# PSUM banks chosen by last use, norm passes spread over more places, and two residual blocks on VectorE in a two-layer decoder trunk

### Which function is being tuned?

```python
x = _layernorm(x, ln_in_g, ln_in_b)
for l in range(DEPTH):                                   # DEPTH = 2
    h = einsum('bsd,dc->bsc', x, w_in[l]) + b_in[l]      # 1024 -> 4864 columns
    q, k, v, g_a, u_b, v_b, g_b, r_a, r_b = _split_cols(h)
    y_a = _swa_sinks(q, k, v, sinks[l]) * silu(g_a)      # window 128, 8 query and 2 key heads of 64
    y_b = _chunked_sgu(gelu(u_b), gelu(v_b), vn_g[l], vn_b[l], w_s[l], b_s[l]) * silu(g_b)
    merged = sigmoid(r_a) * (y_a @ p_a[l]) + sigmoid(r_b) * (y_b @ p_b[l])
    out = merged @ w_out[l] + b_out[l]
    x = _layernorm(ALPHA * x + out, ln_g[l], ln_b[l])
```

### What does the change do?

A bank is now taken as the one of its pool whose last recorded reader or writer stands earliest in the program, over all pools, in place of a counter for each pool. The sgu products get a pool G of their own, banks 5, 6 and 7. In the out region the norm passes of blocks 0 and 1 are issued behind block 2 in place of block 3; those of blocks 2 and 3 are split into the bf16 pass and the residual pass and hang on four hooks. In layer 0 the gain and bias of residual block 2 go from GpSimd behind ("pb", 4) to VectorE behind ("q", 0), and those of block 3, on VectorE already, from ("q", 0) to ("q", 1).

```diff
@@ -234,14 +234,14 @@
     BX, BO, BT = 5, 6, 7
     psX = ps[BX][:].bitcast(BF16)
     psP = ps[BT][:].bitcast(BF16)
-    POOLS = {"A": [0, 1, 2], "S": [3, 4, 5], "W": [0, 1, 2, 3, 4]}
-    bank_ctr = {}
+    POOLS = {"A": [0, 1, 2], "S": [3, 4, 5], "G": [5, 6, 7], "W": [0, 1, 2, 3, 4]}
 
     def next_bank(pool):
-        lst = POOLS[pool]
-        c = bank_ctr.get(pool, 0)
-        bank_ctr[pool] = c + 1
-        return lst[c % len(lst)]
+
+        def last(b):
+            ops = list(P.readers.get(("ps", b), ())) + [P.last_w[k] for k in (("ps", b),) if k in P.last_w]
+            return max([o.idx for o in ops], default=-1)
+        return min(POOLS[pool], key=last)
 
     def mm(out, lhsT, rhs, start, stop, reads, writes):
         P.add("pe", lambda e: e.matmul(out, lhsT, rhs, start=start, stop=stop), reads, writes)
@@ -540,9 +540,11 @@
         last = l == 1
         MT = tuple(("tRb", m) for m in range(8))
         so = [acquire(l, S_WO), acquire(l, S_WO + 1, 1)]
-        def second(j):
+        def to_bf(j):
             if not last:
                 ln_apply("p", j, xbf[:, j, :], ("xbf", j), xres[:, buf, j, :], ("xres", buf, j))
+
+        def second(j):
             ln_apply("p", j, xres[:, buf, j, :], ("xres", buf, j), xres[:, buf, j, :], ("xres", buf, j))
 
         for j in range(4):
@@ -559,14 +561,15 @@
             if j % 2 == 1:
                 ln_rstd("p", j - 1, 4.0 * EPS)
             run_hooks(hooks, ("out", j))
-            if j == 3:
+            if j == 2:
                 ln_bias("p", 0)
-                second(0)
-                second(1)
+                for i in range(2):
+                    to_bf(i)
+                    second(i)
         release(2)
         hook(hooks, ("vb", 2), lambda: ln_bias("p", 2))
-        hook(hooks, ("vb", 3), lambda: second(2))
-        hook(hooks, ("u", 1), lambda: second(3))
+        for i, (k, f) in enumerate(((("vb", 3), to_bf), (("u", 0), second), (("u", 2), to_bf), (("gb", 0), second))):
+            hook(hooks, k, (lambda f, j: lambda: f(j))(f, 2 + i // 2))
 
     def third_hooks(s, hooks, at=(("out", 0), ("out", 1), ("out", 2), ("out", 3)),
                     to=(("vb", 0), ("vb", 1), ("vb", 2), ("u", 0))):
@@ -675,8 +678,8 @@
             if s > 0:
                 hook(hooks, ("r", 4 + j), (lambda j: lambda: load(j))(j))
             hook(hooks, (("r", 15), ("pb", 1), ("pb", 3), ("pb", 5))[j], (lambda j: lambda: app(j))(j))
-            hook(hooks, (("r", 15), ("pb", 1), ("pb", 4), ("q", 0))[j],
-                 (lambda j: lambda: ln_gb(buf, j, 0, "pool" if j < 3 else "dve"))(j))
+            hook(hooks, (("r", 15), ("pb", 1), ("q", 0), ("q", 1))[j],
+                 (lambda j: lambda: ln_gb(buf, j, 0, "pool" if j < 2 else "dve"))(j))
 
     def region_mid(s, hooks):
         t, l = stages[s]
@@ -716,7 +719,7 @@
         release()
 
         def sgu(g):
-            b = next_bank("S")
+            b = next_bank("G")
             for j in range(4):
                 mm(ps[b][:, j * 128:(j + 1) * 128], vnh[:, j, g * 128:(g + 1) * 128], wT_bf[l][:, g, :], True, True,
                    (("vnh", j), ("wT", l)), (("ps", b),))
```

### What does the profiler show before the change?

One profiled execution on the slowest core, in us unless ns is written; L12 is line 12 of the kernel. 1 busy time (PEld: TensorE's weight loads), 2 busy tenths in 40 slices (PEclk: granted clock), 3 DMA queues, 4 the chain that ended last, 5 costly groups with the idle time before them and its releaser, 6 DMA issues.

```text
span 3854.4 us, 61376 instructions; the slowest of 8 cores (3842.1 to 3854.4 us)
## 1 busy us (share of the span) xinstructions
PE 3430.1 (89%) x17968; PEld 1607.3 (42%) x18320; DVE 2364.1 (61%) x5087; ACT 1839.9 (48%) x4091; POOL 1306.7 (34%) x1194
## 2 busy tenths in 40 slices
PE   3662999999999999999999999999999999999996
PEld 1231444444444444444444444444444444444442
DVE  2441666666666666666666666666666666666666
ACT  3431545554444554444455444446544545554442
POOL 0130422434334332245224343334233441334442
PEclk8885999999999999999999999999999999999998
DMA  7799543443444434544435434535345443445342
GB/s 225 240 175 152 161 150 140 170 170 140 148 172 149 158 136 149 186 148 148 148 134 173 176 129 152 174 128 175 132 163 169 160 148 137 142 175 186 116 147 88
DMA packets 103046, 603.97 MB, mean 157 GB/s; under 512 B 11810, under 2 KB 12066, under 8 KB 49060
## 3 DMA queue, kind: packets, MB, share of 16 engines
q1 hardware_dynamic: 101380, 585.68, 44.1%
q0 software_dynamic: 768, 14.16, 3.2%
q10 hardware_dynamic: 576, 0.20, 0.0%
HBM read 566.44 MB, written 61.87 MB: 163 GB/s over the span
## 4 chain that ended last, share of the span: by engine, by line
PE 77%; ACT 7%; issue 4%; DMA 4%; DVE 4%; POOL 2%; another core or an unknown queue 2%; SPq 0%; DVEq 0%; ACTq 0%; POOLq 0%
PE ps L247 73%; ACT Pq L775 2%; POOL Pq L258 2%; DMA xres<-wpk 2%; PE ps L487 2%; PE ps L801 2%; DMA ring<-ws 1%; ACT tRa L255 1%; DVE tRa L268 1%; ACT gbT L255 1%; ACT xT L255 1%; ACT gaT L255 1%; ACT uT L255 1%; ACT L255 0%
## 5 line engine op out<-in xcount | busy, mean ns | idle before, releaser
L247 PE MATMUL ps<-xT,ring 128*128 128x512 bf16 x8255 | 1947.1, 382 | 148.8 <-DMA ring<-ws 68.6
L247 PEld LDWEIGHTS ps<-xT,ring 128*128 128x128 bf16 x8448 | 814.6, 98 | 1124.3 <-issue 217.8
L258 POOL TENSOR_TENSOR xres<-xres,gb 128x512 f32<-128x512 f32 x696 | 901.2, 1299 | 79.7 <-ACT xres L255 3.6
L258 POOL TENSOR_TENSOR Pq<-Pq,rcp 128x512 bf16<-128x512 bf16 x256 | 262.4, 1046 | 1596.9 <-DVE rcp L788 1589.5
L775 ACT ACTIVATE Pq<-ps,nmx 128x128 bf16<-128x128 f32 x1024 | 370.2, 374 | 316.7 <-DVE nmx L268 315.7
L247 PE MATMUL ps<-ring,tRb 128*128 128x512 bf16 x1985 | 454.7, 389 | 59.8 <-DVE tRb L258 52.7
L255 ACT ACTIVATE xres<-xres,sm_p 128x1024 f32<-128x1024 f32 x128 | 157.0, 1238 | 420.6 <-DVE sm_p L268 414.6
L247 PE MATMUL ps<-ring,xT 128*128 128x512 bf16 (+1 forms) x2048 | 306.7, 301 | 26.1 <-ACT qT L255 25.9
L247 PEld LDWEIGHTS ps<-ring,tRb 128*128 128x128 bf16 x2048 | 202.0, 100 | 302.6 <-issue 77.9
L255 ACT ACTIVATE xbf<-xres,sm_p 128x1024 bf16<-128x1024 f32 x64 | 79.0, 1235 | 380.3 <-DVE sm_p L268 380.3
L268 DVE SCALAR_TENSOR_TENSOR xres<-xres,ps 128x512 f32<-128x512 f32 x256 | 174.5, 681 | 138.0 <-PE ps L247 135.3
(11 more groups left out here) (91 smaller groups left out, 3594.9 us busy)
## 6 DMA issues: line engine op xcount, KB each, us to landing
ring<-ws SPq DMA_DIRECT2D x403, 1024.0 KB, 5.8
xres<-x SPq DMA_DIRECT2D x64, 512.0 KB, 8.4
y<-xres SPq DMA_DIRECT2D x64, 512.0 KB, 6.9
stg<-x SPq DMA_DIRECT2D x60, 512.0 KB, 5.9
xres<-wpk SPq DMA_DIRECT2D x54, 512.0 KB, 9.7
ring<-ws SPq DMA_DIRECT2D x31, 512.0 KB, 3.7
ws<-ring SPq DMA_DIRECT2D x13, 1024.0 KB, 12.0
ws<-wpk POOLq DMA_DIRECT2D x13, 1024.0 KB, 47.6
```

The costliest lines, as they stand in the source:

```text
L247: P.add("pe", lambda e: e.matmul(out, lhsT, rhs, start=start, stop=stop), reads, writes)
L258: P.add(eng, lambda e: e.tensor_tensor(out=out, in0=in0, in1=in1, op=op), reads, writes)
```

### How long did it take before?

| what | value |
|---|---|
| median of 3 runs | 3863.44 us (3854.16 to 4091.92) |
| profiled execution: time, span of its slowest core | 3855.97 us, 3854.4 us |
| spans of the 8 cores | 3842.1 to 3854.4 us |
| PE busy | 3430.1 us, 89% |
| DVE busy | 2364.1 us, 61% |
| ACT busy | 1839.9 us, 48% |
| POOL busy | 1306.7 us, 34% |
| chain that ended last | PE 77%, ACT 7%, issue 4%, DMA 4%, DVE 4%, POOL 2% |
| mean granted TensorE clock, share of full speed | 0.969 to 0.972 |

### Did it help?

The edit saved 2.6% of the run time.

The kernel after takes 3757.51 us (median of 4 runs, the lowest 3754.29). Runs in which the cores of a die were held at a lower clock are left out of every ratio and difference here, which leaves 3854.16 and 3863.44 us before and 3754.29, 3754.54 and 3760.49 us after. The ratio is 0.9735, 95% interval 0.970 to 0.977: about 102 us of some 3859 less, where 62 were forecast.

A forecast was written before the change was run, and what follows sets the result against it. The prediction took TensorE to bound the kernel, with gains only through its waits: 70 us of bank waits gained less 8 us lost on VectorE gives 62 us off 3863, so 3801 us, range 3765 to 3850.

The forecast's parts named there:

- What bounds the kernel: Whole kernel: TensorE, busy 89% of the span and 77% of the last-ending chain, so the change pays only through its waits.
- The two kinds of bank waits: TensorE's steady stretch: new banks take most of gaT and mixed, 42 us; earlier norm passes most of vbg, uT, gbT, 47 us.
- I count 70 of the 89 us as gained, since some bank waits will remain: TensorE's waits for gaT, uT, vbg, mixed and gbT: 70 us of their 89 us idle time would be gained.
- The residual block on VectorE: 16 layer-0 stages, pa merges delayed: 1.5 us gained to 2.4 us lost per stage, about 8 us lost in all.
- The strongest way to no gain: VectorE pays the full 6.12 us in all 16 layer-0 stages, 98 us more waiting for tRb, ending near 3872 us.

### Why was the prediction wrong in size and right in direction?

The forecast was 3801 us, 62 us off, in a range of 3765 to 3850, with a chance of 0.33 for a gain of over 2%; the kernel took 3757.51 us, about 102 us or 2.6% off. The direction and the mechanisms held. **The main cause of the gain is that TensorE no longer waits for a PSUM bank from vb to ga, by two separate means: with the norm passes alone issued earlier and spread, the kernel is 64 us faster; with the bank edits alone, 73 us; with both and without the move of the residual blocks, 125 us (3734.7 us).** The two sum to 137 us; the 12 us above 125 are within their intervals. Counted from the start of the third stage to that of the last (medians of all eight cores, worked out from the timelines), the gains are 56 us with the norm passes alone, 63 with the bank edits alone, 118 with both and 102 with the whole change, so there they add.

**What bounds the kernel.** That the change pays through TensorE was right, but not through its idle time alone. The waits in the list of its slowest core fell from 173.4 to 91.1 us, the span from 3854.4 to 3758.9 us; the rest of the gain is time that the profile had booked as busy.

**The two kinds of bank waits.** The split was right: gaT and mixed belong to the sgu products standing in the gate tiles' banks, and uT and vbg to ScalarE's norm passes. With the norm passes alone uT and vbg left the list of waits and gaT (24.3 us) and mixed (16.1 us) stayed; with the bank edits alone it was the other way round (uT 20.3, vbg 18.7 us). gbT, booked with the norm passes, went with the bank edits: 6.0 of 8.8 us stayed with the norm passes alone. Within the bank edits nearly all is sgu's own banks: they alone gave 68 us. The Trainium skill, "Perfetto Trace Analysis", section "Matmuls", says to rotate independent groups of matmuls through different banks so that emptying one overlaps the next group. The trace agrees, and adds that the counters did rotate: it was for the most part the sharing of banks 3 and 4 by two pools that undid it, for with the products moved to banks 5, 6 and 7 the waits for gaT fell from 24.8 to 6.3 us and those for mixed left the list.

**The step that failed: "I count 70 of the 89 us as gained, since some bank waits will remain".** The 89 us are the idle time listed before for the five kinds of waits for a PSUM bank (gaT, uT, vbg, mixed, gbT). None of the five remained, and each wait was worth more than its idle time: the term was 70 us and measured 125 us, the gain without the move of the residual blocks. Core 0 has the record of every matmul in both profiles and divides that gain. Its span fell by 118.5 us, from 3848.3 to 3729.8 us, and TensorE's line before and without the move is:

```profile
PE 3454.1 (90%) x18320; PEld 1608.7 (42%) x18320; DVE 2365.4 (61%) x5087; ACT 1841.7 (48%) x4091; POOL 1307.1 (34%) x1194
PE 3421.0 (92%) x18320; PEld 1607.1 (43%) x18320; DVE 2381.9 (64%) x5087; ACT 1849.8 (50%) x4091; POOL 1300.1 (35%) x1194
```

So 85 us of the gain were idle time and 33 us were booked as busy. Two costs make up most of the 33.

First, the pipeline runs empty. Eight matmuls of 512 columns in a row are recorded as 1.89 us and one alone as 0.38, so in a row they follow each other every (1.89 - 0.38) / 7 = 0.216 us, and a wait also costs the 0.16 us of tail that no next matmul overlaps; those 0.16 us are booked as busy. On core 0 the lists have 175 waits before and 83 in the kernel without the move, so I estimate 92 x 0.16 = 15 us. The profile models the ends of matmuls, so this is an estimate.

Second, the granted clock. Before, it was under full speed in ten of 30 out stretches and in three of 30 ga stretches of the slowest core; with the whole change in none of them there. This is a ga stretch before, first as a stretch (length, busy time of PE, PEld, DVE, ACT and POOL, granted clock, DMA share, GB/s), then as TensorE's timeline:

```profile
1947.34:1957.61 10.27, 9.18 (x39) 4.14 (x41) 3.44 (x5) 1.37 (x2) 0.00 (x0) 0.67 0.00 0
```

```profile
1947.34 0.68 PE L247 MATMUL ps<-wTbf,vnh 128*128 128x128 bf16 x4 [2.46 <-ACT gaT L255]
1947.85 2.51 PE L247 MATMUL ps<-xT,ring 128*128 128x512 bf16 x8
1951.29 0.58 PE L247 MATMUL ps<-wTbf,vnh 128*128 128x128 bf16 x4 [0.93 <-ACT gaT L255]
1951.67 3.62 PE L247 MATMUL ps<-xT,ring 128*128 128x512 bf16 x8
...
1957.83 1.89 PE L247 MATMUL ps<-xT,ring 128*128 128x512 bf16 x8
```

After a wait of 2.46 us the same eight matmuls take 2.51 and then 3.62 us, near double the 1.89 us of full speed (1.2 against 2.4 GHz). None of that is in a list of waits: TensorE counts as busy. Length times the missing share of the clock, summed over out and ga, is 13.6 + 3.4 = 17 us on core 0 before and 5 us there in the kernel without the move, so about 12 us of the gain are clock (18 us from the slowest core before to the slowest without the move). With the 15 us this is 27 of the 33; the other 6 us stay open. The Trainium skill, "TensorE: Matmul & The Clock Gate", section "A second HAM failure mode: psum-queue depth-cycling", tells of a kernel whose small idle times between groups of matmuls on changing PSUM banks let the clock fall and rise again. The trace agrees for these three ga stretches; 18 others with waits kept the full clock, one of them behind a wait of 2.22 us.

**The residual block on VectorE.** The forecast was 8 us lost, within 30 us either way, from 1.5 us gained to 2.4 us lost in each of 16 layer-0 stages. The direction and the range held, and the size was too kind. Taking the move out of the whole change makes it some 22 us faster. Of this, 14 to 17 us, depending on the core, lie between the start of the third stage and that of the last (15.9 us on the slowest core). That part is the move's: a layer-0 stage is on average 1.4 us longer with it (111.2 against 109.8 us in the timelines), in the losing half of the forecast range, a layer-1 stage 0.2 us shorter. The rest, some 6 us, isn't shown to be: the cores reach the third stage after 424.5 to 449.7 us with the move and after 427.7 to 438.2 without it, and on the two slowest cores this alone makes 11.5 of the 26.1 us by which their spans differ (3758.9 and 3732.8 us). The sum behind the 1.4 us: VectorE works 4.9 us longer before the pa merges (eight operations 11.0 us, four 6.2) and uses up 1.0 us of idle time, but its additions into tRb get quicker. Their mean from 450 to 3600 us falls from 633 to 493 ns, nearly all of it in the half that is layer 0, so for eight of them 8 x 2 x 0.14 = 2.2 us: 4.9 - 1.0 - 2.2 = 1.7 us. Why the additions get quicker shows before the change, first in GpSimd's timeline, then in VectorE's:

```profile
1652.74 17.65 POOL L258 TENSOR_TENSOR xres<-xres,gb 128x512 f32<-128x512 f32 x12
...
1671.13 5.49 POOL L258 TENSOR_TENSOR xres<-xres,gb 128x512 f32<-128x512 f32 x4
```

```profile
1676.19 0.71 DVE L258 TENSOR_TENSOR tRb<-tRa,tRb 128x512 bf16<-128x512 bf16 x1
...
1677.60 0.42 DVE L258 TENSOR_TENSOR tRb<-tRa,tRb 128x512 bf16<-128x512 bf16 x1
```

GpSimd's residual work ends at 1676.62 us, and VectorE's addition falls from 0.71 to 0.42 us right behind it. The Trainium skill, "SBUF — State Buffer", section "Who interferes with whom", says that a VectorE instruction with two inputs in SBUF contends with a GpSimd instruction that reads SBUF; the trace agrees, with these 0.71 against 0.42 us.

TensorE's lists show the shift: with the move the waits for tRb, ahead of out, fall from 49.2 to 33.5 us, and new waits for tRa, the banks of the pa merges, add 26.8 us. Relieving GpSimd bought TensorE next to nothing: TensorE's waits on it, for Pq, are 18.9 us with the move and 19.6 without.

**The strongest way to no gain** was that the move costs the full 6.12 us in all 16 stages, 98 us. The mechanism was there, at under a quarter of the price (22 us at most), and the bank waits from vb to ga went away all the same.

### What carries over to other kernels?

When waits of the busiest engine for a PSUM bank go away, book more than their listed idle time: add the tail of the pipeline for each wait, and look whether the granted clock falls behind them. Ask of every bank wait which of two things made it, another pool's tile standing in the bank or a late reader, because they need different cures and their gains then add. Work moved to an engine just ahead of a stretch in which that engine sets the pace is paid there, even if the engine is idle for much of the stage.

### What was not expected of the hardware?

The granted clock does not follow from the length of one wait. The waits for tRb ahead of out are much the same before and in the kernel without the move (on core 0, 46.2 us in 29 waits and 49.1 us in 30), yet there the clock fell in eight of 30 out stretches before and in three without the move. With the norm passes alone and with the bank edits alone it still fell in nine of 30 on the slowest core. Such a stretch with a lowered clock is 1.7 us longer, 15.50 against 13.81 us in the kernel without the move. With the whole change it fell in no out stretch of any of the eight cores. Which part of the work ahead of the wait decides this was not tried.

VectorE's f32 operations on two SBUF inputs have no one price: over the whole kernel after, the same 128x512 form takes from 0.69 to 1.76 us, median 1.57. GpSimd's work at the same time fits as the reason, as for the bf16 additions, but was not varied by itself.
